# An encoder layer on eight cores: weight slots freed at tiles 64, 70 and 86, the steps of the attention heads closer together, the indexer's steps earlier

**Profile.** How to read it: one execution, slowest core, us unless ns; L and a number is a source line. 1 busy time by engine, 2 the same in 40 slices (tenths; PEclk the granted TensorE clock), 3 DMA queues, 4 the chain that set the end, 5 groups by cost and what they waited for, 6 DMA issues and landing times.

```text
span 674.9 us, 7187 instructions; the slowest of 8 cores (667.9 to 674.9 us)
## 1 busy us (share of the span) xinstructions
PE 626.6 (93%) x2820; PEld 289.5 (43%) x2820; DVE 193.5 (29%) x416; ACT 166.4 (25%) x337; POOL 56.1 (8%) x86
## 2 busy tenths in 40 slices
PE   5999899979998999999999999999999999975667
PEld 4777678763226894223333332333333333311112
DVE  3765649953766620023101110111011101000000
ACT  5766542424335640011201110111011101000000
POOL 2000001075342100100000000000000000000000
PEclk9999999989998999999999999999999999999998
DMA  7999916496999579999999999999999999999993
GB/s 223 295 305 337 327 70 210 153 327 191 309 341 320 192 224 335 315 350 328 327 350 335 344 328 348 328 339 322 347 329 330 340 343 339 333 339 343 338 337 120
DMA packets 40620, 202.70 MB, mean 300 GB/s; under 512 B 4816, under 2 KB 11744, under 8 KB 21578
## 3 DMA queue, kind: packets, MB, share of 16 engines
q1 hardware_dynamic: 39882, 200.66, 88.6%
q0 software_dynamic: 704, 1.58, 1.1%
HBM read 201.65 MB, written 0.57 MB: 300 GB/s over the span
## 4 chain that ended last, share of the span: by engine, by line
PE 69%; DMA 15%; DVE 8%; SPq 2%; ACT 2%; issue 1%; POOL 1%; ACTq 0%; POOLq 0%
PE bank L1529 23%; PE bank L1396 15%; DMA w_two<-in_w_down 13%; PE bank L1403 8%; PE bank L1412 4%; PE bank L1381 4%; PE bank L1382 4%; PE bank L1383 4%; DMA x_raw<-in_xT 2%; PE bank L1695 2%; DVE selection L1214 2%; PE bank L1437 2%; SPq L683 2%; DVE top L1212 1%; PE bank L1647 1%; PE bank L1552 1%
## 5 line engine op out<-in xcount | busy, mean ns | idle before, releaser
L1529 PE MATMUL bank<-w_two,x2T 128*66 128x512 f32 x288 | 126.7, 594 | 0.0
L1396 PE MATMUL bank<-w_two,gated 128*64 128x512 f32 x296 | 70.8, 612 | 22.2 <-DMA w_two<-in_w_down 22.2
L1352 DVE SCALAR_TENSOR_TENSOR conv<-bank,conv_par,conv 128x64 f32<-128x64 f32 x88 | 18.9, 278 | 217.2 <-ACT conv L1065 216.8
L1396 PE MATMUL bank<-w_two,x2T 128*64 128x512 f32 x328 | 77.3, 601 | 0.0
L1381 PE MATMUL bank<-w_hi,acts_hi 128*128 128x512 f32 (+2 forms) x192 | 74.1, 386 | 3.2 <-DVE w_lo L1118 2.1
L1529 PEld LDWEIGHTS bank<-w_two,x2T 128*66 128x66 f32 x288 | 39.0, 138 | 85.1 <-issue 85.1
L1382 PE MATMUL bank<-w_lo,acts_hi 128*128 128x512 f32 (+2 forms) x192 | 72.0, 375 | 0.0
L1383 PE MATMUL bank<-w_hi,acts_lo 128*128 128x512 f32 (+2 forms) x192 | 71.6, 373 | 0.0
L1396 PEld LDWEIGHTS bank<-w_two,gated 128*64 128x64 f32 x296 | 19.7, 138 | 71.5 <-DMA w_two<-in_w_down 37.2
L1118 DVE TENSOR_TENSOR w_lo<-w_raw,w_hi 128x1024 fp32r<-128x1024 f32 (+1 forms) x40 | 45.2, 1145 | 13.0 <-ACT w_hi L866 12.8
L866 ACT ACTIVATE w_hi<-w_raw 128x1024 fp32r<-128x1024 f32 (+1 forms) x40 | 38.4, 989 | 20.3 <-PE bank L1383 20.1
(11 more groups left out here) (224 smaller groups left out, 631.1 us busy)
## 6 DMA issues: line engine op xcount, KB each, us to landing
w_two<-in_w_up SPq DMA_DIRECT2D x77, 1024.0 KB, 24.7
w_two<-in_w_down SPq DMA_DIRECT2D x37, 1024.0 KB, 30.5
w_raw<-in_w_in SPq DMA_DIRECT2D x32, 512.0 KB, 17.8
w_two<-in_w_out SPq DMA_DIRECT2D x15, 1024.0 KB, 17.8
w_two<-in_w_q SPq DMA_DIRECT2D x11, 1024.0 KB, 10.7
w_raw<-in_w_up SPq DMA_DIRECT2D x22, 512.0 KB, 24.3
w_two<-in_x_and_v SPq DMA_DIRECT2D x8, 1024.0 KB, 13.2
w_raw<-in_w_down SPq DMA_DIRECT2D x13, 512.0 KB, 30.6
```

The source lines that it names most:

```text
L1352: ins = v.scalar_tensor_tensor(conv[:, j, :], window, cp[:, tap:tap + 1], conv[:, j, :], ALU.mult, ALU.add)
L1396: ins = nc.tensor.matmul(bank[b][OWN * k:OWN * (k + 1), :], lhs(k), tile_of(i)[:, k, :], start=first, stop=last)
L1529: ins = nc.tensor.matmul(bank[b][0:ROWS, :], x2T[:, 2 * j + part, :], tile_of(i)[:, part, :], start=j == 0 and part == 0, stop=j == PAIRS ...
```

**Old kernel.**

| | us |
|---|---|
| median of 3 runs (lowest) | 675.74 (674.79) |
| the profiled execution, its own time | 676.67 |
| its span, first to last instruction, slowest core (2) | 674.9 |
| spans of the eight cores | 667.9 to 674.9 |
| read from memory per core | 201.65 MB, 300 GB/s over the span |

**Computes.**

```
h = rms_norm(x, norm1_g);  proj = h @ w_in
A: 4 heads, differential attention, dense chunk-causal:  a = softmax(s1) - lam * softmax(s2)
B: 8 query heads, 2 key heads, window of 2 chunks, one learned sink per head
C: 4 query heads, one shared key head; keys chosen per query by an indexer:
   score = sum_h iw[h] * relu(iq[h] @ ik);  idx = top_k(score, 128)
o = concat(oa, ob, oc);  x = x + o @ w_out
h = rms_norm(x, norm2_g);  g, u = split(h @ w_up)
x = x + (gelu(causal_dwconv(g)) * u) @ w_down
```

**Patch.** Only numbers of the table change. The indexer's steps stand 1.25 tiles earlier and group A's query steps 1 tile (the turns of the indexer 4.25 and 2.5 tiles, `kturn` of `ckv` 1.5), `hide` stands ahead of `kroot` of `ak`, most slots from the second shared head on stand 0.25 to 1 tile earlier and end at 70.5, `probs` stands at 63.1 and not at 63.99, and four constants are lower.

```diff
-INDEX_END, XQ_BEGIN, A_KEYS_END, C_END, C_SOFT_END, NAT_END, SOFT_END = 33, 37, 50, 62, 65, 54, 73
-SPARE_END, MIX_END, A_END = 62, 90, 90
+INDEX_END, XQ_BEGIN, A_KEYS_END, C_END, C_SOFT_END, NAT_END, SOFT_END = 32, 37, 50, 62, 64, 54, 70
+SPARE_END, MIX_END, A_END = 62, 90, 86
...
-    put(24.25, ("iqturn",))
-    put(24.75, ("ikturn",))
+    put(20, ("iqturn",))
+    put(22.25, ("ikturn",))
     for h in range(IDX_HEADS):
-        put(25.5 + 0.25 * h, ("index", h))
+        put(24.25 + 0.25 * h, ("index", h))
     for r in range(TOPK // 8):
-        put(27.75 + 0.3 * r, ("topk", r))
-    put(34.5, ("hide",))
+        put(26.5 + 0.3 * r, ("topk", r))
+    put(33, ("hide",))
...
-    slots = [42, 44, 46, 48, 49.75, 51, 52.25, 56, 57.5, 59, 60.5, 62, 63.25, 63.75, 65, 66, 66.75, 68, 68.75, 69.25, 70, 70.5,
-             71.25, MIX_END - 1.75]
+    slots = [42, 44, 46, 48, 49.75, 51, 52.25, 56, 57.25, 58.5, 59.75, 61.25, 62.75, 63.75, 65, 65.75, 66.5, 67.5, 68, 68.5, 69, 69.75,
+             70.5, MIX_END - 1.75]
...
-    put(XV_AT - 0.01, ("probs",))
+    put(XV_AT - 0.9, ("probs",))
```

More of the change, by code:

```diff
@@ L168, in program_steps @@
     put(15.75, ("lam",))
-    for name, norm, root, scale, turn, apart in (("ckv", 17, 18.5, 20, 25.25, 0.25), ("ak", 32, 33.75, 36, 38.25, 0.5), ("bkv", 40, 41.5, 44.5, 51.5, 1)):
+    for name, norm, root, scale, turn, apart in (("ckv", 17, 18.5, 20, 23.75, 0.25), ("ak", 32, 33.75, 36, 38.25, 0.5), ("bkv", 40, 41.5, 44.5, 51.5, 1)):
         b = BLOCK[name]
@@ L178, in program_steps @@
     put(18, ("iw",))
-    for name, norm, scale, turn in (("aq", 28.25, 29.25, 30.25), ("cq", 52.25, 53.75, 55.25), ("bq0", 58.5, 61, 63), ("bq1", 65.5, 66.75, 67.5)):
+    for name, norm, scale, turn in (("aq", 27.25, 28.25, 29.25), ("cq", 52.25, 53.75, 55.25), ("bq0", 58.5, 61, 63), ("bq1", 65.5, 66.75, 67.5)):
         b = BLOCK[name]
```

**Outcome.** New time over old: 0.990, so faster.

The changed kernel takes **669.20 us** (median of four runs, 668.52 to 670.59); the kernel before took 675.74 beside it. Some executions ran in a slower state, with a lower clock on one die (here one of the kernel before, 702.72 us), and all times and ratios here leave these out. The ratio is 0.990 with a 95% interval of 0.9884 to 0.9915, so 6.5 us are won where 11.1 were forecast. The profiled execution took 668.52 us (676.67 before) and its slowest core 666.7 (674.9); the mean of the eight spans fell from 671.6 to 664.4, by 7.3.

What follows compares the result with a forecast made beforehand. Bound: landing of the last w_down weights. PE earlier by 3.7 + 2.7 + 0.9 - 1.0 = 6.3 us, plus 4.8 from earlier load gates, makes 11.1: 675.74 - 11.1 = 664.6 us, range 658 to 671.5.

Steps and rivals of the forecast that it cites:

- The keys' chain and the lower clock behind it: Group A's keys, PE's transposes near 148 us: shorter wait wins 3.7 us, half-speed clock going with it 2.7.
- Rival 2: Keys' root stays late on crowded VectorE or behind GpSimd's mask, wait and clock remain: 671.0 us; chance 0.12.
- rival 4: Weight stream gives nothing back, its rate falls as eight cores start it earlier: about 675 us; chance 0.07.
- Rival 3: Lower clock falls all the same, at the keys' transposes or elsewhere: 667.3 us; chance 0.15.
- rival 1: Values stretch: waits are hidden and clock holds, 3.6 us won instead of a loss: 660.0 us; chance 0.20.
- The 2.7 for the clock: PE's work from 148.56 to about 153.9 us: half-speed clock goes with the wait before it, 2.7 us won.
- Rival 5: Tiles 65 to 71: PE stands still for each head's whole 2.4 us chain, kernel slower at 680.9 us; chance 0.04.
- The gate at 86: Weight loads let go at tile 86 instead of 88: without it the stream's 4.8 us gain would be 2.1.
- the turns at tiles 20 to 22: Indexer's query and key turns moved into PE's holes of 1.6 and 1.0 us: 0.9 us won.
- 1.0 us lost: Values stretch: closer heads' steps bring 2.9 us of new waits against 1.9 gone for probs_lo.
- From there 3.1 us each: Weight loads after tile 120's landing at 260.8 us: each 1 MB load takes 3.1 us.
- the 4.8 of the gates: Loads let go at earlier tiles: load behind tile 90 lands at 282.2 us instead of 287.0, 4.8 won.

Runs made afterwards that it cites:

- index_only: Kernel before with only the indexer's steps moved and INDEX_END 32; slots, probs, SOFT_END and A_END as before; 679.39 us, ratio 0.9933.
- rest_only: Changed kernel with the indexer's steps and INDEX_END 33 as before; slots, probs and other constants changed; 687.00 us, ratio 1.0038.
- shared_slots: Changed kernel with the first thirteen slots (shared heads) and C_SOFT_END 65 of before; 671.08 us, ratio 0.9918.
- mask_64: Changed kernel with GpSimd's mask of the last bias table at 64 instead of 65.5; 670.66 us, ratio 0.9914.
- old_slots: Changed kernel with the slots, C_SOFT_END 65 and SOFT_END 73 of before; 679.46 us, ratio 0.9934.
- a_end_90_again: Changed kernel with A_END back at 90, run on a chip granting 0.99 of the clock; 678.45 us, ratio 0.9932.
- index_third: Kernel before with the indexer's steps alone moved, third run, on the last group's chip; 669.84 us, ratio 0.9899.
- group 1: First four follow-up kernels, halves and single parts of the change, on one chip where the kernel before took 685.35 us.
- group 2: Second four follow-up kernels, the same questions on a chip granting 0.99 of the clock, where the kernel before took 682.80 us.

**Why the prediction was right in kind and too large.**

**Right.** The bound is the landing of the last weights, before and after. The keys' chain and the lower clock behind it were the largest gain: 6.4 forecast, 6.0 measured as the mean of the cores and 6.5 on core 2, with no wait before the transposes and a clock of 1.00 to 154 us; index_only against rest_only shows that it is the indexer's steps that do it. Rival 2 is out, and rival 4 with it, since the stream keeps 338 GB/s from 280 us on. Rival 3 is out: the one lower clock that is left before 600 us is the one of the values stretch, which the kernel before had too, and it is as long as before. That also puts rival 1 out, which wanted it gone, and the waits there grew (below). The 2.7 for the clock holds where it lay 6.8 us long: the gain from tile 38 to 40 is 6.3 to 6.8 us on these four cores and 5.2 to 5.6 on the others. The rounds were over at 124.3 and the last sum at 132.5, each some 2 us before the estimate, on a PE that was itself 2.2 us early. `hide` cost nothing. Rival 5 had its mechanism (PE waits for a chain of the heads) and far too large a price. The gate at 86 is worth 2.1 (ledger) to 3.1 (medians) beside the gate at 70, where the prediction had 2.7.

**Too small: the turns at tiles 20 to 22.** 0.9 forecast (bound 2.6), 1.7 measured as the mean of the cores; on core 2 1.5 us of waits are gone.

**The first step that failed: "1.0 us lost" by the closer steps of the heads.** It was 3.3 (2.6 to 4.0 by core), close to the bound of 3.5. The new waits were counted from tile 65 on only, as 2.9. From there on they are 4.3 on core 2, and 6.2 with those that the count left out. The 1.34 at tile 58 is a shared head's chain: its scaling now stands behind 3.5 us of VectorE's additions for the queries of bq0, since the slots moved to 57.25 and 58.5; with the slots of before it is gone (shared_slots). The 1.04 at tile 66 comes from GpSimd's mask (mask_64): the prediction had seen the long scaling (1.61 at 220.34 in the earlier trace rows) and priced it at the keys' chain, where it did not happen, and not at the place where the row stood. And the 1.9 won on probs_lo was no win: in old_slots, with the slots of before, it came back as 0.85 for `mixed` and 1.3 for w_lo, and PE lost 0.2 from tile 58 to 70 where index_only lost 0.4. Behind that wait the next one was near, and the prediction had not asked what is late next there.

**The second: "From there 3.1 us each", and with it the 4.8 of the gates.** That price was taken from 280 to 560 us. In the stretch where it was used the stream is slower at the same share. The window of the changed kernel from 236 to 248 us:

```profile
236.00:248.00 12.00, 12.00 (x104) 12.00 (x103) 3.46 (x5) 4.92 (x10) 0.00 (x0) 1.00 0.99 297
```

The six loads of 1 MB that land between 237.5 and 258.1 take 3.43 us each (3.47 as the mean of the cores, 3.3 to 3.7 by core; 297 to 324 GB/s); 0.33 too much for each of five or six is 1.6 to 2.0 us, about the 1.5 that lacks between the 4.8 and the 3.3 that the stream had won at the load of tile 132. The first load behind the gate (5.6 us to its landing, mean of the cores, for 5.5) and the six behind these (21.4 us for 21.4) are as forecast. The prediction's "2.1" for the gate at 70 without the one at 86 was wrong as well: it is 0.1 (a_end_90_again, tile 70 to load 132). And filling the 5.8 us of idle engines was no gain of that size: the idle time of 205 to 280 us, mean of the cores, is 13.9 us before and 14.1 after. It moved ahead to 205 to 235, where PE's lead shrank while the loads of before were already there.

The sum with the measured terms, and the 0.3 ahead of tile 20: 0.3 + 1.7 + 6.0 - 3.3 + 2.6 = 7.3, the mean of the spans; the forecast's was 0.9 + 6.4 - 1.0 + 4.8 = 11.1. The median of the whole kernel, the slowest of eight cores each time, fell by 6.5.

**Open.** Why the share of 0.99 carries only 297 GB/s in 236 to 248 us wasn't tried, so that the slow stretch is what the second step had wrong is shown, and its cause is not. Nor is it shown why the end keeps 0.6 less than the load of tile 132 had won (index_third gains 1.4 there); differences of this size between runs have no cause that I can name.

**What to carry to other kernels.**

A change in two halves deserves a price for each half on its own: here one half did all the work, and the other one bought a gate with PE time that was worth as much. Where a wait is to go, walk the same engine's queue on to what is late next, and look for a long instruction of GpSimd beside a short one of VectorE on that chain. Gates that open loads work as a set: closing one hole of a stream opens the next unless its gate moves too. A rate belongs to the stretch in which it was read.

**What the runs showed of the hardware.**

- **A granted clock of 0.81 that no wait precedes.** On the chip of group 1 the clock stands at 0.81 for stretches in which PE is busy without a break (518 to 521 us above; 0.89 is the mean of 400 to 560 us), between the two levels of 1.2 and 2.4 GHz. PE was the bound there and the kernel before took 685.35 us, 9.6 more than on the first chip. The Trainium skill ("TensorE: Matmul & The Clock Gate", Seeing it yourself) tells of a peak-current limiter that takes a die to 13/16 of the clock (0.8125) once three of its cores run dense matmuls; the trace agrees with the level. In the other groups and on the first chip the kernels ran at a mean of 0.97 to 1.00 on every core, so it depends on the chip too.
- **VectorE stands still for the rest of GpSimd's instruction**: 1.91 us for 0.35 when it starts 0.06 us into a mask of 1.82, and 1.61 when it starts 0.39 us into one of 1.84.
- **The stream's rate differs by chip**: 338 GB/s from 280 to 560 us on the first, 333 to 337 in group 2, where the kernel before took 7.1 us more; 1% of the stream's 430 us is 4 of these, and the rest stays open.
- **A wait of about 2 us can be followed by the lower clock, and need not be**: the wait of 1.91 us for probs_lo is on all eight cores of the kernel before, and on six of them the clock falls to 0.50 for 3.4 us within 1.4 us of its end; on cores 5 and 7 it does not fall.
